# Splitting y untransposed and turning it in the read-back DMA, in a hybrid attention block

**Profiler page.** One profiled execution on the slowest core, in us unless ns is written; L12 is line 12 of the kernel. 1 busy time (PEld: TensorE's weight loads), 2 busy tenths in 40 slices (PEclk: granted clock), 3 DMA queues, 4 the chain that ended last, 5 costly groups with the idle time before them and its releaser, 6 DMA issues. The chain is left out here.

```text
span 2692.8 us, 73525 instructions
## 1 busy us (share of the span) xinstructions
PE 2426.5 (90%) x27422; PEld 1668.7 (62%) x27422; DVE 1630.4 (61%) x4289; ACT 1654.6 (61%) x4629; POOL 1456.8 (54%) x2384
## 2 busy tenths in 40 slices
PE   5699989997989999989999999899889998799998
PEld 4476576665766666657666666586666665644443
DVE  7635689775445897863548988645469886311111
ACT  5457878565578886654778866557778765411121
POOL 6434555677576566666775567667755565400000
PEclk9799999998999999999999999999999999899999
DMA  5358988645599897455898875457988743663331
GB/s 194 100 109 146 155 149 147 118 96 126 119 173 163 142 169 128 93 115 115 162 173 149 164 135 104 97 131 141 175 154 161 139 85 80 161 191 100 93 110 47
DMA packets 942749, 357.31 MB, mean 133 GB/s; under 512 B 768420, under 2 KB 927148, under 8 KB 942380
## 3 DMA queue, kind: packets, MB, share of 16 engines
q1 hardware_dynamic: 935800, 334.77, 63.1%
q0 software_dynamic: 6592, 17.83, 2.4%
HBM read 89.16 MB, written 35.23 MB: 46 GB/s over the span
## 5 line engine op out<-in xcount | busy, mean ns | idle before, releaser
L1571 POOL TENSOR_TENSOR rows<-rows 128x512 f16<-128x512 f32 (+3 forms) x864 | 870.2, 1022 | 608.8 <-ACT rows L1477 602.3
L1306 PE MATMUL job<-wt,big 128*128 128x128 f16 x10752 | 694.2, 221 | 11.3 <-DVE planes L1584 9.2
L1306 PE MATMUL job<-big,wt 128*128 128x512 f16 x2688 | 673.4, 384 | 28.1 <-DVE wt L1590 22.2
L1306 PEld LDWEIGHTS job<-wt,big 128*128 128x128 f16 x10752 | 639.8, 99 | 47.6 <-DVE planes L1584 13.6
L1477 ACT CAST rows<-rows 128x512 f16<-128x512 f32 (+3 forms) x864 | 463.8, 550 | 209.8 <-DMA rows<-rows 142.5
L1622 DVE TENSOR_SCALAR_CACHE_REDUCE rows<-scores 128x512 f32<-128x512 f32 (+3 forms) x704 | 399.2, 590 | 198.7 <-PE scores L1352 105.8
L1367 PE MATMUL mixed<-values,rows 128*128 128x64 f16 (+1 forms) x8544 | 432.1, 201 | 94.1 <-DMA rows<-rows 76.7
L1367 PEld LDWEIGHTS mixed<-values,rows 128*128 128x128 f16 x8544 | 380.7, 99 | 214.2 <-DMA rows<-rows 114.7
L1502 ACT ACTIVATE rows<-rows,neg_max 128x512 f32<-128x512 f32 (+3 forms) x704 | 447.0, 637 | 99.8 <-DVE neg_max L1630 99.3
L1352 PE MATMUL scores<-stack 128*128 128x512 f16 (+3 forms) x1600 | 428.3, 350 | 47.2 <-DVE rows L1622 27.5
L1306 PEld LDWEIGHTS job<-big,wt 128*128 128x128 f16 x2688 | 246.5, 99 | 277.1 <-DVE wt L1590 23.7
(11 more groups left out here) (159 smaller groups left out, 2890.7 us busy)
## 6 DMA issues: line engine op xcount, KB each, us to landing
stack<-planes SPq DMA_DIRECT2D x160, 192.0 KB
ws<-w_in SPq DMA_DIRECT2D x56, 512.0 KB, 4.6
y_halves<-y_out_halves SPq DMA_DIRECT2D x64, 256.0 KB, 3.2
rows<-rows SPq DMA_TRANSPOSE x864, 3.3
rows<-x SPq DMA_DIRECT2D x16, 512.0 KB, 5.3
temps<-w_out POOLq DMA_DIRECT2D x64, 128.0 KB, 3.0
out_weight_halves<-temps POOLq DMA_DIRECT2D x64, 128.0 KB, 3.4
planes<-y_halves SPq DMA_DIRECT2D x8, 1024.0 KB, 8.1
```

The source lines that it names most:

```text
L1306: last = nc.tensor.matmul(dst, lhs, rhs, start=(k0 == 0 and q == 0), stop=(k1 == KT and q == len(pairs) - 1))
L1571: nc.gpsimd.tensor_tensor(halves_of(tau, 1, w), scored(plan.chunk_at(g, m, k0), 0, w), halves_of(tau, 0, w), ALU.subtract).then_inc(low_po ...
```

**Timings so far.**

| what | us |
|---|---|
| median of three | 2696.31 |
| the profiled execution, its own time | 2694.59 |
| its span in the trace | 2692.8 |
| PE busy | 2426.5 (90%) |
| ACT busy | 1654.6 (61%) |
| DVE busy | 1630.4 (61%) |
| POOL busy | 1456.8 (54%) |
| first matmul of the output product starts at | 2346.87 |
| transposing DMA of the weights, 864 issues, median from issue to landing | 3.3 |
| read-back of y, 8 issues of 1024 KB into planes, median to landing | 8.1 |
| one row of 128 queries of the output product, 96 matmuls | 20.72 |

**Task.**

```python
h = _rmsnorm(x, pre_norm[l])
proj = h @ w_in[l]
(a_q, a_k, a_v, sb_q, sb_k, sb_v, f_q, f_k, f_v, f_logit, m_q, gate) = jnp.split(proj, COL_SPLITS, axis=-1)
o_a = _rmsnorm(_diff_attention(qa, ka, va, rel_bias, lam), diff_head_norm[l]) * (1.0 - lam_init)
o_b = _stick_breaking(...)
o_c = _forgetting_attention(..., log_f)
o_m = _memory_attention(m_q heads, km, vm)          # 256 memory rows
y = jnp.concatenate([_merge(o_a), _merge(o_b), _merge(o_c), _merge(o_m)], axis=-1)
y = y * jax.nn.silu(gate)
x = x + _rmsnorm(y @ w_out[l], post_norm[l])
```

**Modification.**

- The transposes of y on TensorE, and the job banks that they took, are gone. The halves are made of the untransposed y: high on ScalarE, low on VectorE (on GpSimd for stick steps), both from SBUF. They are stored row by row, and a transposing DMA reads them back from DRAM for the output product.
- Except for diff steps the copy out of `o_bank` is gone: VectorE multiplies the bank by the row's factor and the gate straight from PSUM. For diff steps ScalarE still copies, and VectorE instead of GpSimd multiplies.
- The memory unit's scores read Q from the planes where it is projected to, and not from a copy in the stack; the unit after it projects K and V first and Q last.
- The planner got new ranks and a margin for each kind of work.

```diff
-    y_dram = nc.dram_tensor("y_halves", (2, D_MIX, SEQ), F16, kind="Internal").ap()
+    y_dram = nc.dram_tensor("y_halves", (SEQ, YT, 2, P), F16, kind="Internal").ap()
...
+        def load_row(sp, i, landed):
+            sp.dma_start_transpose(yl[i // 2 % 2][:, i % 2].rearrange("p k h s -> p (k h) s"),
+                                   y_dram[i * P:(i + 1) * P].rearrange("s k h f -> s (k h f)")).then_inc(landed, 16)
...
@@ stacks
-                    if not UNIT[t].has_k:
-                        sp.dma_start(stack[:, 0:2, at], planes[:, HQ:LQ + 1, at]).then_inc(stacked[c], 16)
-                        return
@@ out_weights
+                    sp.wait_ge(s_full, plan.last_chunk[len(UNIT) - 1])
                     sp.wait_ge(y_stored[0], STORE * (Y_GROUPS // 2 - 1))
-                    src = y_dram[:, :, 0:2 * P].rearrange("h (k f) s -> f h k s", f=P)
-                    for h in range(2):
-                        sp.dma_start(yl[0][:, h], src[:, h]).then_inc(y_in[0], 16)
+                    for i in range(2):
+                        load_row(sp, i, y_in[0])
@@ scores, mem
-                            parts.append((0, w, stack[:, a, i * P:(i + 1) * P], KM[:, b, :]))
+                            parts.append((0, w, planes[:, (HQ, LQ)[a], i * P:(i + 1) * P], KM[:, b, :]))
@@ mix
                     if first and g:
-                        pe.wait_ge(o_copied, g)
+                        if KINDS[g - 1] == "diff":
+                            pe.wait_ge(o_copied, DIFF_STEP[g - 1] + 1)
+                        else:
+                            pe.wait_ge(posted, g)
@@ TensorE
-                    if op == "y":
-                        bank = bank_of(plan.y_job[g])
-                        pe.wait_ge(posted, g + 1)
-                        nc.tensor.transpose(bank[:, 0:P], y_f[:, g % 2, :], ident[:, :]).then_inc(j_full, 1)
@@ ScalarE
-                        nc.scalar.activation(o_copy[:, s], o_bank[:, s], ACT.Copy, scale=rz[:, g % 2, h:h + 1])
+                    if op == "y_hi":
+                        act.wait_ge(posted, g + 1)
+                        nc.scalar.activation(y_half(g, 0), y_f[:, g % 2, :], ACT.Copy, scale=y_scale(g)).then_inc(y_hi, 1)
@@ GpSimd
-                        nc.gpsimd.tensor_tensor(y, o_copy[:, :], gate, ALU.mult).then_inc(posted, 1)
+                    if op == "y_lo":
+                        pool.wait_ge(y_hi, g + 1)
+                        nc.gpsimd.tensor_tensor(y_half(g, 1), y_f[:, g % 2, :], y_half(g, 0), ALU.subtract) \
+                            .then_inc(y_low_pool, 1)
@@ VectorE
+                def post(g):
+                    if g >= 2:
+                        y_split(dve, g - 2)
+                    dve.wait_ge(j_free, plan.gate_job[g][0] + 1)
+                    if kind == "diff":
+                        dve.wait_ge(o_copied, DIFF_STEP[g] + 1)
+                        dve.wait_ge(root_step, (DIFF_STEP[g] + 1) * ROOT)
+                        nc.vector.scalar_tensor_tensor(y, o_copy[:, :], root[:, 0:1], gate, op0=ALU.mult, op1=ALU.mult)
+                        return
+                    dve.wait_ge(pv_done, mixed(g))
+                    if kind == "stick":
+                        nc.vector.scalar_tensor_tensor(y, o_bank[:, 0:P], 0.5 / W_SCALE, gate, op0=ALU.mult, op1=ALU.mult)
+                        return
+                    dve.wait_ge(norm_done, NORM_AT[g])
+                    for h in range(heads):
+                        last = nc.vector.scalar_tensor_tensor(y[:, s], o_bank[:, s], rz[:, g % 2, h:h + 1], gate[:, s],
+                                                              op0=ALU.mult, op1=ALU.mult)
+                    last.then_inc(posted, 1)
+                def y_low(g):
+                    dve.wait_ge(y_hi, g + 1)
+                    nc.vector.scalar_tensor_tensor(y_half(g, 1), y_f[:, g % 2, :], y_scale(g), y_half(g, 0),
+                                                   op0=ALU.mult, op1=ALU.subtract).then_inc(y_low_dve, 1)
```

More of the change, by code:

```diff
@@ L57 @@
 RANK = {
[L58 to L65, removed]
-}
-AHEAD = {"mem": 0.69706, "stick": 0.45424, "diff": 0.38565, "forget": 0.64415}
-SLACK, LATE = 3.48854, 13.35844
+    "pe": {"mix": 4.37083, "score": 4.93189, "gate": 5.45902, "project": 6.22450},
+    "act": {"convert": 1.51011, "beta": 1.75349, "take": 2.98226, "y_hi": 3.00000, "stick": 3.19225,
+            "job": 4.42739, "hi": 4.85840, "exp": 6.81126},
+    "dve": {"combine": -0.72934, "weigh": 1.14857, "lo_dve": 1.52081, "widen": 1.88437, "ylo": 1.93750,
+            "low": 2.34038, "near": 3.14865, "post": 5.53313, "scan": 7.54308, "norm": 7.56883,
+            "copy": 8.11743},
+    "pool": {"lo": 3.44002, "ylo_pool": 6.42438, "root": 8.60646, "wo": 8.88735},
+    "sp": {"stacks": -0.49115, "store": 1.28120, "sums": 2.46883, "turn": 5.35916, "strip": 6.09775,
+            "pairs": 6.28052, "near_in": 13.10196},
+}
+AHEAD = {"mem": 1.00000, "stick": 0.49799, "diff": 0.19753, "forget": 0.68448}
+SLACK, LATE = 17.43511, 15.40620
+MARGIN = {
+    "mix": 0.16545, "score": 0.00000, "gate": 0.00000, "project": 0.21100, "hi": 0.00000,
+    "lo": 0.00000, "copy": 0.00000, "exp": 0.96462, "weigh": 0.00000, "y_hi": 0.12453}
 DVE_LOW = {"mem": 0, "stick": 0, "diff": 0, "forget": 0}
@@ L190, in __init__, with taken_by, after_mem, stack_user @@
         for t in range(1, len(UNIT)):
-            self.converts += [(t, kind) for kind in ((Q, K, V) if UNIT[t].has_k else (Q,))] + [(t, G)]
+            if UNIT[t].has_k:
+                self.converts += [(t, kind) for kind in ((Q,) if self.after_mem(t) else (Q, K, V))] + [(t, G)]
+            else:
+                self.converts += [(t, Q)] + [(t + 1, kind) for kind in (K, V) if t + 1 < len(UNIT)] + [(t, G)]
         self.conv_of = {c: n for n, c in enumerate(self.converts)}
-        self.job_of, self.gate_job, self.y_job = {}, {}, {}
+        self.job_of, self.gate_job = {}, {}
         self.orders = {e: [] for e in ENGINES}
-        self.low_count = {}
+        self.low_count, self.y_low = {}, {}
         self.run()
+    def taken_by(self, g):
+        return ("take" if self.kinds[g] == "diff" else "post", g)
+    def after_mem(self, t):
+        return t > 0 and not UNIT[t - 1].has_k
+    def stack_user(self, t):
+        return t - 2 if self.after_mem(t) else t - 1
+    def q_read(self, t, c):
+        return self.chunks[(t - 1) * self.nt + 4 * c + 3][-1][0]
     def place_slots(self):
@@ L311, in queues @@
                                   1.31, 2.7))
-                need = [("turn", tau)] + ([("take", g - 1)] if g and at == 0 else [])
+                need = [("turn", tau)] + ([self.taken_by(g - 1)] if g and at == 0 else [])
                 if UNIT[t].has_k and at == 0:
@@ L317, in queues @@
                                  0.02 + tiles * 3 * each * PE_ROW, PE_LAG))
[L318 to L321, removed]
+            done = [("gate", g)]
             if kind == "diff":
+                q["take"].append((("take", g), ("take", g), [("mix", self.t_chunks[g][-1][0])]
+                                  + ([("post", g - 1)] if i else []), 0.19, 0.1))
                 q["take"].append((("square", g), ("square", g), [("take", g)], 0.42, 0.08))
                 q["norm"].append((("variance", g), ("variance", g), [("square", g)], 0.72, 0.0))
-                q["post"].append((("root", g), ("root", g), [("variance", g)], 3.35, 0.0))
+                q["root"].append((("root", g), ("root", g), [("variance", g)], 3.35, 0.0))
                 done.append(("root", g))
+            else:
+                done.append(("mix", self.t_chunks[g][-1][0]))
             if kind in ("forget", "mem"):
@@ L329, in queues @@
                 q["norm"].append((("norm", g), ("norm", g), [("exp", last)]
-                                  + ([("take", g - 2)] if g >= 2 else []), 0.35, 0.0))
+                                  + ([("post", g - 2)] if g >= 2 else []), 0.35, 0.0))
+                done.append(("norm", g))
             if g >= 2:
-                done.append(("y", g - 2))
+                done.append(("y_lo", g - 2))
             q["post"].append((("post", g), ("post", g), done,
-                              0.8 if kind == "diff" else 0.45, 0.08))
-            q["y"].append((("y", g), ("y", g), [("post", g)], 0.11, PE_LAG))
+                              {"diff": 0.6, "forget": 0.45}.get(kind, 0.28), 0.08))
+            need = [("post", g)]
+            if i % 4 == 0 and g >= 8:
+                need.append(("store", g - 5))
+            q["y_hi"].append((("y_hi", g), ("y_hi", g), need, 0.28, 0.08))
+            low = kind in Y_LOW_POOL
+            q["ylo_pool" if low else "ylo"].append((("y_lo", g), ("y_lo", g), [("y_hi", g)], 0.46 if low else 0.35, 0.08))
+            self.y_low[g] = len(q["ylo_pool" if low else "ylo"])
             q["gate"].append((None, ("gate", t, G, g), [("w", t, G)] + ([("post", g - 2)] if g >= 2 else []),
@@ L343, in queues @@
                 per = nt // chunks
```

(104 more changed lines are left out.)

49 lines of the change are left out of this document (21 added, 28 removed).

**Predicted.** The prediction took TensorE to bound the kernel where the change acts. Its terms summed as 2696 - 68 - 14 - 5 - 10 + 12 + 6 = 2617 us, range 2575 to 2660.

**After the run.** Faster: a run takes 2.2% less time than it did.

The changed kernel takes 2636.9 us (median; 2634.15 to 2637.46), against 2695.01 us for the kernel before in the same rounds. The ratio is 0.9783, with a 95% interval of 0.9766 to 0.98, so it is 58 us faster. 2617 us were forecast, and 79 us of gain. The profiled execution has a span of 2635.5 us and a mean granted clock of 0.977 (0.976 before). The two clocks are all but equal, so the clock hardly bears on this comparison.

A forecast was written before the change was run, and what follows sets the result against it.

The forecast's parts named there:

- TensorE bounds the kernel; the time falls by what leaves it: Attention stretches: TensorE busy 458 of 500 us; removing the 256 transposes of y saves their 68.3 us of busy time.
- The waits ahead of the transposes: TensorE waits 13.6 us in front of the transposes of y, mostly for GpSimd's gate product; 14 us counted as saved.
- The memory unit's copy into the stack: Dropping this copy removes part of TensorE's 12.6 us of waiting for the stack; 5 us taken as saved.
- 10 us less of waiting for turned weights: TensorE waits 76.7 us for the transposing DMA; relieving GpSimd and ScalarE, with the new plan, saves 10 us.
- 12 us for the bank that VectorE frees: VectorE, possibly inside a long scan, now frees the products' bank instead of ScalarE's 273 ns copy; 12 us added over 256 steps.
- 6 us at the start of the output product: Transposing DMAs read y's first two rows ahead of the output weight, already waited for 3.6 us; 6 us added.
- 65 us more on VectorE: VectorE gets about 65 us more work, which it can hold at 65% busy in the stretch.

**Why the prediction was right in direction and range, and wrong in its largest term.**

The main cause of the measured 58 us is that the product with the gate left GpSimd for VectorE, which reads the bank in PSUM itself. Alone, on the kernel before, with all transposes still on TensorE, it made the kernel 31 us faster (ratio 0.9885). Of the 46.7 us between the traces of the two, 34.9 were waits of TensorE; the other 11.8 were busy time for the same matmuls, at a granted clock of 0.981 against 0.976. The other half of the change, y split untransposed, made the kernel before 21 us slower when made alone (1.0077), partly at a lower granted clock (0.963 in its trace, 0.976 before). With the products moved it pays: both together, and the memory unit's Q from the planes, under the planner's old ranks, were 46 us faster (0.9829). The new ranks bring the rest, about 14 us, to the 0.9776 of the changed kernel measured again. The two halves don't add up: -31 and +21 give -10, not -46. Why the second is a loss alone and a gain with the first is not shown.

The prediction's steps, one by one:

- **"TensorE bounds the kernel; the time falls by what leaves it", 68 us. Wrong, and the step that failed.** The prediction took the busy row of the 256 transposes of y, 68.3 us, for the gain. First, the slot is smaller than the row: the next matmul started 0.12 us after a transpose whose record lasted 0.28, and putting 256 of them back into the changed kernel raised PE's busy time by 30.2 us for a row of 72.1. Second, even the slot cost nothing that could be measured: with the transposes put back as mere work, one at the head of each gate job and waiting for nothing, the kernel took 0.9779 of the time of the one before, where the changed kernel took 0.9776, and PE's idle time fell by 29.4 us. At "90% busy" TensorE still had some 250 us in which it did nothing, and work that nobody waits for went in there. By the page "Perfetto Trace Analysis" of the Trainium skill (Identifying the Most-Contended Engine), the busy share of matmuls is no good measure of how close a kernel is to its limit, because they are pipelined; the arithmetic done and the busy share of the weight loads are to be read instead. The trace agrees: PEld was at 62% before, while PE stood at 90%, and 30 us of added work found room.
- **The waits ahead of the transposes, 14 us.** They went (10.8 and 1.9 us were for GpSimd's product), but with y alone taken off TensorE the kernel was 21 us slower, so they were not a gain by themselves.
- **The memory unit's copy into the stack, 5 us.** TensorE's wait for the stack fell by 8.8 us (12.6 to 3.8), but most of that is not owed to the copy: with Q through the stack again the wait was 5.8 us, and the kernel took 2623 us, no more than without (ratios 0.976 and 0.9776). Ahead of the memory units' scores TensorE waits longer for VectorE instead, 26.5 us where it was 9.6 before and 11.9 with Q through the stack again:

```profile
L1393 PE MATMUL scores<-values,planes 128*128 128x256 f16 x192 | 33.4, 297 | 26.6 <-DVE rows L1641 26.5
```

- **10 us less of waiting for turned weights.** It did not fall in the first trace of the changed kernel (76.7 to 79.7 us), and fell by 5.4 us in the second (71.3). But the sentence it stood on, that GpSimd and ScalarE "both run ahead of the transposing DMA", is the nearest that the prediction came to the real cause, at a third of the 31 us that moving the products gave alone. 192 of GpSimd's products had kept its queue idle for 87.9 us, waiting for gates, copies and TensorE; the low halves of the weights stood behind them in the same in-order queue. ScalarE's copies in turn waited 47.9 us for GpSimd (38.1 + 9.8):

```profile
ACT o_copy L1491 <- POOL y_f L1537: 38.1, 18, 4.0
...
ACT o_copy L1488 <- POOL y_f L1539: 9.8, 13, 1.1
```

With the products moved alone, GpSimd was busy for 154 us less, and PE's idle time fell by 34.9 us. That moving the products is the cause, and not TensorE's work, is what the runs show. Which of the two queues, or the earlier release of the bank, counted most was not tried apart, nor how much of the 87.9 us held up low halves.
- **12 us for the bank that VectorE frees.** Mis-sized, in a harmless direction: TensorE waited 7.5 us for the bank (4.7 + 2.2 + 0.6) where it had waited 1.8, and of these only 2.8 us were for VectorE; the 4.7 were for ScalarE's copies in diff steps.
- **6 us at the start of the output product.** Right: 3.6 became 10.0 us. The transposing loads of y sit ahead of the weight's in the queue and hold it up for 9.41 us:

```profile
2276.54 9.41 SPq L1220 DMA_TRANSPOSE planes<-y_halves  x2
2286.04 6.06 SPq L1268 DMA_DIRECT2D big<-out_weight_halves  x9
2290.59 1.86 PE L1434 MATMUL scores<-big,planes 128*128 128x512 f16 x4 [10.04 <-DMA big<-out_weight_halves]
```

- **65 us more on VectorE.** It was 95 us. The rows of the products alone come to 105.0 us (34.2 + 30.4 + 22.4 + 18.0), and the low halves cost 25.0 us more than before (94.8 against 69.8), though 64 of the 256 had gone to GpSimd; the rows overlap in part, and the combining of scores in diff steps got shorter (91.8 to 82.6 us in its largest row). The low half of y took 282 ns on average when its source was a bank, and takes 497 ns from SBUF. Its median is still 291 ns; the mean comes from single ones, the longest of them 3.13 us. The timeline of the changed kernel there (start us, us):

```profile
1880.95 3.13 DVE L1744 SCALAR_TENSOR_TENSOR y_out_halves<-y_f,y_out_halves 128x128 f16<-128x128 f32 x1
1881.14 2.42 POOL L1588 TENSOR_TENSOR rows<-rows 128x512 f16<-128x512 f32 x2
1883.37 1.01 POOL L1571 TENSOR_SCALAR temps<-temps 128x256 f32<-128x256 f32 x1
```

These lines show that VectorE's instruction ends only when two subtractions of GpSimd are over. Both of its tensor inputs lie in SBUF. By the page "SBUF — State Buffer" of the Trainium skill (SBUF: two separate sides), GpSimd (where it reads SBUF itself) and a VectorE instruction with two SBUF inputs lock one pair of ports against each other, each for its whole instruction. The trace agrees: 61 of the 192 low halves took over 400 ns, and 57 of these ran while GpSimd was in a two-input operation from SBUF; on average it was in one for 83% of the duration of the 61. Of the 192 products of forget and memory steps, which read PSUM, 135 ran beside one too, and none took over 352 ns. By the page the instruction that starts first gets the ports; here VectorE's record starts 0.19 us ahead of GpSimd's and yet ends last, so that part is not borne out by this row.

So the sum came near (2617 for 2636.9 us) by luck: 68 us of TensorE's work, which cost nothing that could be measured, stood in for what moving the products and replanning gave.

**What to carry to other kernels.**

An engine that is 90% busy is not yet the bound: put the work that is to go back in as a dummy that nobody waits for, and see whether the time moves, before its row is counted as gain. Small instructions on a side engine can cost the kernel time though that engine is only half busy: the products of 0.46 us on GpSimd (54% busy) cost 31 us where they stood, in a queue that also feeds the transposing DMA. Judge a change of two halves by running each alone, and look at the granted clock of each run; here one half cost 21 us by itself, partly at a lower clock, and was worth 15 on top of the other (46 - 31, with the memory unit's Q, which gave nothing when it alone was taken back).

**What the runs showed of the hardware.**

- An f32 transpose of 128 x 128 on TensorE shows 0.28 us, but the next matmul starts 0.12 us after it (medians of 256).
- Reading 128 queries of y (1 MB) from DRAM with the transposing DMA took 7.1 us (into planes) and 7.6 us (into rows) from issue to landing, less than the plain loads of 1 MB before (8.1 and 9.7 us). As a queue entry it holds SP's queue for about 5 us, so what is issued behind it starts that much later.
- VectorE's products from PSUM never took over 352 ns; the same kind of instruction from two SBUF tiles ranged from 266 to 3126 ns, nearly always long beside a two-input operation of GpSimd (57 of the 61 over 400 ns).
- The same 27166 matmuls kept TensorE busy for 2381.7 us at a mean granted clock of 0.977, and for 2411.0 us at 0.963.
